# The weight ring of a mixture-of-experts layer as eight places of 2 MB instead of sixteen of 1 MB

**Profiler page.** One profiled execution on the slowest core, in us unless ns is written; L12 is line 12 of the kernel. 1 busy time (PEld: TensorE's weight loads), 2 busy tenths in 40 slices (PEclk: granted clock), 3 DMA queues, 4 the chain that ended last, 5 costly groups with the idle time before them and its releaser, 6 DMA issues.

```text
span 1142.6 us, 13128 instructions
## 1 busy us (share of the span) xinstructions
PE 1074.8 (94%) x4810; PEld 423.4 (37%) x4810; DVE 338.3 (30%) x666; ACT 156.4 (14%) x278; POOL 17.9 (2%) x37
## 2 busy tenths in 40 slices
PE   3979888999999999999999999999999999999996
PEld 2866445333333333333333333333333323232322
DVE  2386548313131313131313131303131221213132
ACT  2317222010101010101010101010110101010100
POOL 1300000000000000000000000000000000000000
PEclk9998896899999999999999999999999999999998
DMA  9903225899999999999999999999999999999992
GB/s 347 375 14 78 91 91 218 346 409 424 422 422 424 422 422 425 424 424 424 424 424 422 424 425 423 422 425 423 424 423 424 424 423 424 424 424 422 424 422 101
DMA packets 60354, 422.11 MB, mean 369 GB/s; under 512 B 7369, under 2 KB 7593, under 8 KB 11158
## 3 DMA queue, kind: packets, MB, share of 16 engines
q1 hardware_dynamic: 58656, 418.10, 88.5%
q0 software_dynamic: 1136, 2.71, 0.7%
q10 hardware_dynamic: 534, 0.92, 0.2%
HBM read 420.43 MB, written 2.33 MB: 370 GB/s over the span
## 4 chain that ended last, share of the span: by engine, by line
PE 66%; DMA 15%; SPq 10%; DVE 4%; ACT 2%; issue 2%; ACTq 1%; DVEq 0%
PE ps L1402 25%; DMA ring<-in_w_gate_up_dram 15%; PE ps L1430 15%; SPq L255 8%; PE ps L1364 8%; PE ps L1446 4%; PE ps L1098 4%; PE ps L1259 3%; PE ps L1410 2%; PE ps L1121 2%; SPq L258 1%; PE ps L1128 1%; PE ps L1381 1%; ACT ring L486 1%; DVE regC L720 1%
## 5 line engine op out<-in xcount | busy, mean ns | idle before, releaser
L1402 PE MATMUL ps<-ring,regA 128*64 128x512 f32 x1536 | 341.5, 594 | 10.7 <-DMA ring<-in_w_gate_up_dram 10.3
L1402 PEld LDWEIGHTS ps<-ring,regA 128*64 128x64 f32 x1536 | 108.5, 137 | 236.0 <-issue 201.3
L1430 PE MATMUL ps<-ring,regA 128*64 128x512 f32 x768 | 177.4, 605 | 0.8 <-issue 0.7
L1048 DVE TENSOR_SCALAR regA<-ps 128x512 f32<-128x512 f32 x32 | 22.1, 691 | 423.8 <-PE ps L1410 423.8
L596 ACT ACTIVATE regA<-regA 128x512 f32<-128x512 f32 x32 | 20.1, 629 | 666.5 <-DVE regA L1048 666.5
L1062 DVE COPY regA<-ps 64x512 f32<-64x512 f32 x64 | 44.1, 688 | 205.5 <-PE ps L1430 204.5
L1364 PE MATMUL ps<-regA 128*128 128x512 f32 (+1 forms) x192 | 100.3, 649 | 0.0
L1430 PEld LDWEIGHTS ps<-ring,regA 128*64 128x64 f32 x768 | 53.0, 138 | 99.2 <-issue 97.4
L1446 PE MATMUL ps<-regA 128*128 128x512 f32 (+1 forms) x136 | 68.2, 626 | 0.0
L1364 PEld LDWEIGHTS ps<-regA 128*128 128x128 f32 (+1 forms) x192 | 32.3, 194 | 67.0 <-issue 67.0
L1042 DVE TENSOR_TENSOR x_row<-x_row,ps 128x512 f32<-128x512 f32 x68 | 42.3, 682 | 3.3 <-PE ps L1446 2.6
(11 more groups left out here) (276 smaller groups left out, 746.7 us busy)
## 6 DMA issues: line engine op xcount, KB each, us to landing
ring<-in_w_gate_up_dram SPq DMA_DIRECT2D x192, 1024.0 KB, 26.2
ring<-in_w_down_dram SPq DMA_DIRECT2D x96, 1024.0 KB, 26.2
hT_t<-in_w_gate_up_dram SPq DMA_DIRECT2D x16, 1024.0 KB, 26.6
regA<-in_w_gate_up_dram SPq DMA_DIRECT2D x16, 1024.0 KB, 27.0
regC<-in_w_gate_up_dram SPq DMA_DIRECT2D x16, 1024.0 KB, 27.2
regD<-in_w_gate_up_dram SPq DMA_DIRECT2D x16, 1024.0 KB, 27.6
regA<-in_w_down_dram SPq DMA_DIRECT2D x8, 1024.0 KB, 26.8
regC<-in_w_down_dram SPq DMA_DIRECT2D x8, 1024.0 KB, 27.0
```

The source lines that it names most:

```text
L1048: dve.tensor_scalar(g_sb, gu[:, 0::2], LIMIT, None, ALU.min).then_inc(m_g, 1)
L1402: mm = pe.matmul(ps[64 * h:64 * h + 64, 1 + n, :], xT[:, kt, 64 * odd:64 * odd + 64], w[:, 1024 * h + 512 * n:1024 * h + 512 * n + 512], s ...
L1430: mm = pe.matmul(ps[64 * n:64 * n + 64, 4, :], actT[:, j, 64 * h:64 * h + 64], w[:, 1024 * t + 512 * n:1024 * t + 512 * n + 512], start=(s ...
```

**Old kernel.**

| | before |
|---|---|
| median of 3 runs | 1144.62 us (1144.36 to 1147.15) |
| profiled execution | 1144.44 us, span 1142.6 us |
| TensorE busy | 1074.8 us, 94% |
| VectorE, ScalarE busy | 338.3 us, 156.4 us |
| HBM read | 420.43 MB, 370 GB/s over the span |
| transfer of one 1 MB piece, issue to landing | 26.2 us median |

**Computes.**

```python
h = xb @ w_gu[e] + b_gu[e]            # w_gu[e] is 1024 x 2048, w_dn[e] is 1024 x 1024
g = jnp.minimum(h[:, 0::2], SWIGLU_LIMIT)
up = jnp.clip(h[:, 1::2], -SWIGLU_LIMIT, SWIGLU_LIMIT)
act = (up + 1.0) * (g * jax.nn.sigmoid(SWIGLU_ALPHA * g))
return act @ w_dn[e] + b_dn[e]
```

**Change tried.** The ring has eight places of 2 MB. A gate-up piece has two neighbouring rows of the matrix in each partition, a down piece four, each 16 KB that lie in one run in HBM, so an expert is six pieces instead of twelve. For this the transposes of tokens and of activations take every second and every fourth column, in place of neighbouring ones and every second. `hT_t` and `regC` become one tile, and `regD` is joined to `regA`, so that two places of 16 KB fit over them; some small tiles in `regA` move. Four pieces (again 8 MB) are issued at the start; the three that were issued behind the output projection now go with the later ones, behind the router's norm and the stores of the states. The work of TensorE per expert is the same matmuls.

```diff
--- before.py
+++ after.py
@@ -42,8 +42,10 @@
 CAP = 64
 N_OVER = 16
 ITEMS = E + N_OVER
-PIECES = 12
-SLOTS = 16
+PIECES = 6
+GU = 4
+SLOTS = 8
+PIECE = 4 * FF
 POS0 = 4096
 EPS = 1e-6
 SCALE = HD ** -0.5
@@ -80,14 +82,15 @@
         def sem(name):
             return ctx.enter_context(nc.semaphore(name))
 
-        ring = sb("ring", [P, PIECES, 2 * FF])
-        regA = sb("regA", [P, KT * D_IN])
+        ring = sb("ring", [P, 6, PIECE])
+        regA = sb("regA", [P, KT * D_IN + 5 * T + NC * (3 + NP_)])
         con = sb("con", [P, NCONST])
         x_row = sb("x_row", [P, NT, D])
         xq = sb("xq", [P, D // 4])
-        hT_t = sb("hT_t", [P, KT * T])
-        regC = sb("regC", [P, 2 * NC * T])
-        regD = sb("regD", [P, 5 * T + NC * (3 + NP_)])
+        regX = sb("regX", [P, KT * T + 2 * NC * T])
+        hT_t = regX[:, 0:KT * T]
+        regC = regX[:, KT * T:]
+        regD = regA[:, KT * D_IN:]
         qk = regD[:, 0:5 * T].rearrange("p (c t) -> p c t", c=5)
         vT = sb("vT", [P, T])
         xe = regD[:, 5 * T:].rearrange("p (c t) -> p c t", c=NC)
...
-        extra = [regA[:, 5640:5640 + 2 * FF], regC[:, 0:2 * FF], regD[:, 0:2 * FF], hT_t[:, 0:2 * FF]]
-
-        slot = ([ring[:, s, :] for s in range(8)] + extra[0:3] + [ring[:, s, :] for s in range(8, PIECES)]
-                + extra[3:4])
...
+        tail = KT * D_IN + 5 * T + NC * (3 + NP_)
+        slot = [ring[:, s, :] for s in range(6)] + [regA[:, tail - PIECE:tail], regX[:, 0:PIECE]]
...
@@ -251,16 +252,17 @@
                 sp.dma_start(w_in[:, k, :], a["w_in"][0, P * k:P * k + P, :]).then_inc(s_win[k], 16)
 
             def load_piece(s, e, j):
-                if j < KT:
-                    sp.dma_start(slot[s], w_gu[bass.ds(e * D + j * P, P), :]).then_inc(s_slot[s], 16)
+                if j < GU:
+                    src = w_gu[bass.ds(e * D + j * 2 * P, 2 * P), :].rearrange("(p t) n -> p t n", t=2)
+                    sp.dma_start(slot[s].rearrange("p (t n) -> p t n", t=2), src).then_inc(s_slot[s], 16)
                 else:
-                    src = w_dn[bass.ds(e * FF + (j - KT) * 2 * P, 2 * P), :].rearrange("(p t) n -> p t n", p=P)
-                    sp.dma_start(slot[s].rearrange("p (t n) -> p t n", t=2), src).then_inc(s_slot[s], 16)
+                    src = w_dn[bass.ds(e * FF + (j - GU) * 4 * P, 4 * P), :].rearrange("(p t) n -> p t n", t=4)
+                    sp.dma_start(slot[s].rearrange("p (t n) -> p t n", t=4), src).then_inc(s_slot[s], 16)
 
             def load_first(i):
                 load_piece(i, i // PIECES, i % PIECES)
 
-            for i in range(KT):
+            for i in range(4):
                 load_first(i)
 
 
@@ -275,15 +277,11 @@
             sp.wait_ge(S["pv"], 2)
             sp.dma_start(gf_bc, a["g_ffn_norm"].to_broadcast([P, D])).then_inc(s_gf, 16)
 
-            sp.wait_ge(S["outp"], 4)
-            for i in range(KT, KT + 3):
-                load_first(i)
-
             sp.wait_ge(S["xn"], NT)
             sp.dma_start(tokens, a["tokens"][:, :]).then_inc(s_tok, 16)
             sp.dma_start(bias_dn, a["b_down"][0]).then_inc(s_tok, 16)
             sp.wait_ge(s_stout, 16 * 4)
-            for i in range(KT + 3, SLOTS - 1):
+            for i in range(4, SLOTS - 1):
                 load_first(i)
 
 
@@ -1370,8 +1368,8 @@
                 pe.wait_ge(m_xr, 2 * g + (half + 1))
                 pe.sem_inc(m_passed, 1)
                 for j in range(4):
-                    c = 512 * half + P * j
-                    mm = transpose(ps[:, 7 - half, P * j:P * j + P], xg[:, c:c + P], P)
+                    c = 512 * half + 2 * P * (j // 2) + j % 2
+                    mm = transpose(ps[:, 7 - half, P * j:P * j + P], xg[:, c:c + 2 * P - 1:2], P)
                 mm.then_inc(m_xtr, 1)
 
             def slot_sums():
@@ -1396,13 +1394,15 @@
 
                 odd = x % 2
                 for kt in range(KT):
-                    w = landed(r, x, kt, over)
+                    if kt % 2 == 0:
+                        w = landed(r, x, kt // 2, over)
                     for n in range(2):
                         for h in range(2):
+                            c = 2048 * (kt % 2) + 1024 * h + 512 * n
                             mm = pe.matmul(ps[64 * h:64 * h + 64, 1 + n, :], xT[:, kt, 64 * odd:64 * odd + 64],
-                                           w[:, 1024 * h + 512 * n:1024 * h + 512 * n + 512],
-                                           start=(kt == 0), stop=False)
-                    mm.then_inc(m_used, 1)
+                                           w[:, c:c + 512], start=(kt == 0), stop=False)
+                    if kt % 2:
+                        mm.then_inc(m_used, 1)
                 pe.wait_ge(s_bgu[odd], p * 32 + 32)
                 pe.sem_inc(m_passed, 1)
                 for n in range(2):
@@ -1415,23 +1415,21 @@
 
                 pe.wait_ge(m_act, q + 1)
                 for j in range(4):
-                    c0 = 2 * P * (j // 2) + j % 2
-                    mm = transpose(ps[:, 3, P * j:P * j + P], act_sb[:, c0:c0 + 2 * P - 1:2], P)
+                    mm = transpose(ps[:, 3, P * j:P * j + P], act_sb[:, j:j + 4 * P - 3:4], P)
                 mm.then_inc(m_atr, 1)
 
             def down(p, r, x, over, ahead=False):
 
                 pe.wait_ge(m_aT, p * 2 + (x % 2 + 1))
-                for s in range(4):
-                    w = landed(r, x, KT + s, over)
-                    for t in range(2):
-                        h, j = divmod(2 * s + t, 4)
+                for h in range(2):
+                    w = landed(r, x, GU + h, over)
+                    for j in range(4):
                         for n in range(2):
                             mm = pe.matmul(ps[64 * n:64 * n + 64, 4, :], actT[:, j, 64 * h:64 * h + 64],
-                                           w[:, 1024 * t + 512 * n:1024 * t + 512 * n + 512],
-                                           start=(s == 0 and t == 0), stop=(s == 3 and t == 1))
+                                           w[:, 1024 * j + 512 * n:1024 * j + 512 * n + 512],
+                                           start=(h == 0 and j == 0), stop=(h == 1 and j == 3))
                     mm.then_inc(m_used, 1)
-                    if ahead and s == 1:
+                    if ahead and h == 0:
                         x_transposes(p + 1, 1)
 
             def place_quarters(lhs, rhs):
```

More of the change, by code:

```diff
@@ L115, in hybrid_layer @@
         ident = cc("ident")
-        w_in = regA[:, :].rearrange("p (k n) -> p k n", k=KT)
+        w_in = regA[:, 0:KT * D_IN].rearrange("p (k n) -> p k n", k=KT)
         w_out = regA[:, 0:KT * D].rearrange("p (k n) -> p k n", k=KT)
@@ L127, in hybrid_layer @@
         tq = w_in[:, 4:8, NC * T:NC * T + T]
-        k_rows = w_in[:, 4:6, 5 * T:5 * T + P]
+        k_rows = vT[:, 0:2 * P].rearrange("p (n d) -> p n d", n=2)
         xT = regA[:, 0:1024].rearrange("p (k t) -> p k t", k=KT)
@@ L140, in hybrid_layer @@
         xg = x_row[:, 2, :]
-        xn_row = regA[:, 10416:10416 + NT * D].rearrange("p (i n) -> p i n", i=NT)
+        xn_row = regA[:, 8192:8192 + NT * D].rearrange("p (i n) -> p i n", i=NT)
         def chosen(n0, n):
-            return regA[:, 13488 + n0:13488 + n0 + n]
+            return regA[:, 11264 + n0:11264 + n0 + n]
         place_cols = chosen(0, NT * ITEMS).rearrange("p (i m) -> p i m", i=NT)
@@ L150, in hybrid_layer @@
         idxg = chosen(694, 3)
[L151 to L154, removed]
-        extra = [regA[:, 5640:5640 + 2 * FF], regC[:, 0:2 * FF], regD[:, 0:2 * FF], hT_t[:, 0:2 * FF]]
-        slot = ([ring[:, s, :] for s in range(8)] + extra[0:3] + [ring[:, s, :] for s in range(8, PIECES)]
-                + extra[3:4])
+        tokens = regA[:, 6160:6160 + T]
+        bias_dn = regA[0:E, 6424:6424 + D]
+        gateT = regA[0:E, 5632:5632 + T]
+        gated = regA[:, 5896:5896 + T]
+        tail = KT * D_IN + 5 * T + NC * (3 + NP_)
+        slot = [ring[:, s, :] for s in range(6)] + [regA[:, tail - PIECE:tail], regX[:, 0:PIECE]]
         def at(x, j):
             return divmod(PIECES * x + j, SLOTS)
-        scr = ring[:, 8:12, :].rearrange("p s n -> p (s n)")
+        scr = ring[:, 4:6, :].rearrange("p s n -> p (s n)")
         h_row = scr[:, 0:3072].rearrange("p (i n) -> p i n", i=NT)
@@ L176, in hybrid_layer @@
         gf_bc = scr[:, 3072:4096]
-        hT = hT_t[:, :].rearrange("p (k t) -> p k t", k=KT)
+        hT = hT_t.rearrange("p (k t) -> p k t", k=KT)
         kcT = kc
```

**Estimate beforehand.** The prediction took the expert weight stream as the bound: 1144.6 + 2.0 (later stream start) + 1.8 (last gate-up piece) - 8.8 (longer rows) = 1139.6 us. It predicted 1140 us, range 1127 to 1149.5.

**Outcome.** Run time stayed within half a per cent, down by 0.44%.

The kernel with eight places of 2 MB takes 1139.56 us (median of 8 runs, 1138.45 to 1140.24), the kernel before, run beside it, 1144.80 us (8 runs, 1139.55 to 1147.15). The ratio is 0.9956, with a 95% interval of 0.9943 to 0.9970. The profiled execution took 1139.47 us, its span is 1137.6 us, 5.0 us less than before.

The account below looks back on a forecast made before the run.

Parts of the forecast that it names:

- What bounds it: Expert loop: the stream of 402.7 MB of weights sets the end; TensorE alone would end roughly 30 us sooner.
- The gain by rate: Weight stream in the expert loop: rows of 16 KB instead of 8 KB run 1% faster, minus 8.8 us.
- The cost per row, the estimate: DMA rows: 7 KB at 421 GB/s against 8 KB at 424 give 10 to 15 ns per row, about 2.5% faster.
- The cut to 1%: Weight stream: of the about 2.5% possible for 16 KB rows, the prediction took 1%, 8.8 us.
- The coarse steps: Ring of weight places: places come free by 2 MB instead of 1 MB, adding 2.0 us early and 1.8 at the end.
- The matmuls behind the last gate-up piece: End of the expert loop: 16 matmul records instead of 8, 1.94 us become about 3.7, plus 1.8.
- The later start of the stream: DMA gap at 220 to 230 us: it ends one 1 MB piece of TensorE work later, about 2 us.
- the case without any gain by rate: Weight stream: engines already at their byte rate, only coarser steps left, 1148.5 us; slower had a chance of 0.25.
- Filling three pieces later: Behind the router norm: should cost nothing, as the ring is still full before TensorE frees a place.

**Why the net was right, and what it was made of.**

The main cause of the gain: each contiguous run of 16 KB replaces two of 8 KB, and a run costs the DMA engine about 9 ns besides its bytes. The end of this kernel is set by the stream of expert weights. With the eight places kept and only the runs cut back to 8 KB, the steady rate fell from 428 to 422 GB/s and the time rose from 1139.6 to 1153.3 us. That is worth 13.7 us; the eight places themselves take about 9 us back (the old 1 MB transfers in the new places: 1154.0 us against 1145.1), and the two leave about 5; 5.2 us was measured. The number of transfers is not the cause: with each 2 MB transfer split in two and the runs left at 16 KB, the rate stayed at 428 GB/s and the kernel took 1140.8 us. What was not tested apart from the length of a run is the order in which HBM is read, which changes with it.

The forecast of 1139.6 us hit the measured time in part by luck. It took 8.8 us for the longer runs, which are worth 13.7, and 3.8 us for the new places, which cost 8.9; each was about 5 us too small, and the two cancel.

- **What bounds it: right.** The prediction said that TensorE falls back to the stream and only its rate, the idle time ahead and the tail count. In the trace after, the DMA share is 1.01 from 240 to 700 us and from 700 to 1100 us, and the last gate-up piece lands 5.7 us sooner, which the span repeats with 5.0 us.
- **The gain by rate: right as a net rate, too small as the effect of the run.** The prediction took 1%, 8.8 us. The rate went from 424 to 428 GB/s; the 372 MB (424 GB/s over 877 us) then take 869 us, 8.2 us less. The Trainium skill, page "DMA: Bandwidth & Descriptors", section "Where 436 GB/s comes from", puts the ceiling at 435.2 GB/s, set by the ports into SBUF; the measured lengths of 4, 8 and 16 KB extrapolate to about 435. The same page, section "Why small descriptors are slow (HBM only)", tells of a fixed overhead per packet of the DMA engine. What is measured here is about 9 ns per run, 3% of a run of 8 KB; that it is this overhead no run shows.
- **The cost per row, the estimate: a little high, and scaled down by a guess.** From the mixer's input weights in 7 KB rows (421 GB/s) against 8 KB rows (424) it came to 10 to 15 ns per row and 2.5%. Rows twice as long save half of that per 8 KB, 5 to 7.5 ns of 309 or 1.6 to 2.4%, so 2.5% was above its own estimate. Measured in one layout it is 9 ns, and 8 to 16 KB is worth 1.4% (422 to 428). The cut to 1% was caution, not a reading of a row, and it happened to stand in for a loss that the prediction did not know.
- **The coarse steps: right where they were named.** The matmuls behind the last gate-up piece were put at plus 1.8 us; they are 3.65 instead of 1.94, plus 1.7, though the whole tail grew by only 0.7, as the down matmuls got 1.0 us shorter. The later start of the stream was put at 2.0 us; 15 GB/s less over 45 us (195 to 240 us) are 1.6, and refilling the old sixteen places by pairs costs 1.5 to 2.8 us, at the edge of the noise.
- **The step that was missing: the eight places slow the stream.** The prediction had 3.8 us as the whole price of the new layout and so put the case without any gain by rate at 1148.5 us. With the transfers of before in the new places the kernel takes 1154.0 us, 5.5 us more than that: the rate is 422 instead of 424 GB/s, 4.1 us on 372 MB, and 1.4 us are not accounted for. The cause of the lower rate is not settled. It is neither the size of a transfer (in the eight places 1 MB and 2 MB with runs of 8 KB both give 422) nor the refill in pairs (424 in the sixteen).
- **Filling three pieces later: right.** The DMA engines idle longer before 170 us, but they have filled the ring and wait again before TensorE frees its first place (share 0.33 from 190 to 200 us).

**What to carry to other kernels.**

Where a weight stream keeps all DMA engines full, the length of the contiguous run still pays beyond 8 KB: about 9 ns per run, so 3% from 4 to 8 KB and 1.4% from 8 to 16 KB, while splitting a 2 MB transfer in two changed nothing clear of noise. Price the larger pieces with it: the last piece is worked off behind its landing, and coarser refills start the stream later. When a change alters both the runs and the places, test them apart, as here one hid a loss of 9 us under a gain of 14.

**What was not expected of the hardware.**

- The rate of a full stream was not the same in both rings: identical 1 MB transfers of 8 KB runs went at 424 GB/s into sixteen places and at 422 into eight. What about the places makes the difference is open.
- Matmuls with a 64-column stationary operand overlapped much more while the two halves of the output partitions took turns. With each half done for all of its sixteen matmuls before the other, the 64 records of a gate-up took 25.80 us instead of 13.73 at the same clock. The Trainium skill, page "TensorE: Matmul & The Clock Gate", section "Part 3: Packing small matmuls — row/col tiling", describes such matmuls on separate tiles of the array as running concurrently; the two times agree with that.
- The mixer's output weights come in three transfers with runs of 4 KB: two that fill 64 neighbouring partitions each, then one over all 128. At a full DMA share the first two moved 212 GB/s and the third 415 (kernel before):

```profile
106.00:112.00 6.00, 4.31 (x24) 2.88 (x26) 3.12 (x7) 3.19 (x8) 1.08 (x2) 0.89 1.02 212
...
117.00:120.00 3.00, 3.00 (x11) 1.99 (x10) 1.23 (x2) 2.00 (x2) 0.00 (x0) 0.58 1.04 415
```

  So the run's length is not the reason. The first two also read the rows of the matrix in another order, and neither difference was tried alone.
